# Reordering the four engines' work in a gated DeltaNet head so that the three thirds of a level stand together

**Trace summary.** How to read it: one execution, slowest core, us unless ns; L and a number is a source line. 1 busy time by engine, 2 the same in 40 slices (tenths; PEclk the granted TensorE clock), 3 DMA queues, 4 the chain that set the end, 5 groups by cost and what they waited for, 6 DMA issues and landing times.

```text
span 912.3 us, 20938 instructions; the slowest of 8 cores (906.4 to 912.3 us)
## 1 busy us (share of the span) xinstructions
PE 863.5 (95%) x8789; PEld 792.5 (87%) x8789; DVE 419.2 (46%) x1030; ACT 382.6 (42%) x940; POOL 126.4 (14%) x169
## 2 busy tenths in 40 slices
PE   4698999989999999999999999999999999999996
PEld 2598988989888898988989898888998899999996
DVE  0867430027567575776747566465223421110004
ACT  4842452153655636466463654714435202110023
POOL 2212033112131311113112130100000010000000
PEclk9899999989999999999999999999999999999999
DMA  9111254510111001110101100382796587886880
GB/s 270 46 48 47 78 165 151 165 67 24 48 47 48 23 7 48 50 49 27 35 17 49 48 5 2 102 250 66 226 321 190 168 271 245 287 285 212 293 227 26
DMA packets 32630, 107.96 MB, mean 118 GB/s; under 512 B 3672, under 2 KB 7640, under 8 KB 32152
## 3 DMA queue, kind: packets, MB, share of 16 engines
q1 hardware_dynamic: 31368, 106.08, 36.8%
q10 hardware_dynamic: 1168, 0.52, 0.2%
HBM read 103.86 MB, written 2.73 MB: 117 GB/s over the span
## 4 chain that ended last, share of the span: by engine, by line
PE 85%; DVE 4%; ACT 4%; issue 3%; DMA 2%; POOL 1%; ACTq 0%; DVEq 0%; SPq 0%; POOLq 0%
PE bank L1169 20%; PE bank L1900 17%; PE bank L350 5%; PE bank L1244 5%; PE bank L610 5%; PE bank L632 4%; PE bank L1200 2%; PE bank L1195 2%; PE bank L1198 2%; PE bank L1218 2%; PE bank L1292 2%; PE bank L1325 2%; PE bank L1322 1%; PE bank L1300 1%; PE bank L1303 1%
## 5 line engine op out<-in xcount | busy, mean ns | idle before, releaser
L1169 PE MATMUL bank<-h_hi,w_lo 128*128 128x344 f32 x384 | 137.6, 358 | 0.0
L1169 PE MATMUL bank<-h_lo,w_hi 128*128 128x344 f32 x384 | 123.2, 321 | 0.0
L1169 PE MATMUL bank<-h_hi,w_hi 128*128 128x344 f32 x384 | 123.1, 321 | 0.0
L1900 PE MATMUL bank<-normed,late_block 128*128 128x136 f32 x640 | 75.1, 279 | 1.2 <-DVE normed L2215 0.7
L1900 PEld LDWEIGHTS bank<-normed,late_block 128*128 128x128 f32 x640 | 74.4, 190 | 1.8 <-DVE normed L2215 0.9
L1169 PEld LDWEIGHTS bank<-h_hi,w_lo 128*128 128x128 f32 x384 | 72.9, 190 | 3.0 <-issue 0.2
L1169 PEld LDWEIGHTS bank<-h_lo,w_hi 128*128 128x128 f32 x384 | 73.0, 190 | 0.3 <-issue 0.2
L1169 PEld LDWEIGHTS bank<-h_hi,w_hi 128*128 128x128 f32 x384 | 72.6, 189 | 0.0
L1900 PE MATMUL bank<-u_squared,late_block 128*128 128x136 f32 x512 | 59.5, 279 | 0.0
L1900 PEld LDWEIGHTS bank<-u_squared,late_block 128*128 128x128 f32 x512 | 59.4, 190 | 0.0
L1244 PE MATMUL bank<-h_own,late_block 128*128 128x136 f32 x384 | 55.7, 286 | 0.0
(11 more groups left out here) (380 smaller groups left out, 1846.6 us busy)
## 6 DMA issues: line engine op xcount, KB each, us to landing
late_block<-in_blocks SPq DMA_DIRECT2D x130, 512.0 KB, 6.0
block<-in_blocks SPq DMA_DIRECT2D x49, 512.0 KB, 4.4
x<-in_x_cols SPq DMA_DIRECT2D x3, 1376.0 KB, 13.3
x_rows<-in_x_rows SPq DMA_DIRECT2D x8, 448.0 KB, 3.3
x_own<-in_x_cols SPq DMA_DIRECT2D x1, 544.0 KB, 11.6
out_y<-y SPq DMA_DIRECT2D x2, 272.0 KB, 2.1
state_s<-in_S SPq DMA_DIRECT2D x1, 512.0 KB, 4.2
out_S_p<-state ACTq DMA_DIRECT2D x8, 64.0 KB, 1.7
```

Source lines behind the costliest of these rows:

```text
L1169: ins = pe.matmul(bank[:, 0:GW], w[:, s, k, :], x[:, k, o], start=(k == 0 and i == 0), stop=(k == KT - 1 and i == 2))
L1900: ins = pe.matmul(bank[:, 0:OWN], w[:, k, :], rhs[:, k, :], start=(start and k == 0), stop=(stop and k == KT - 1))
```

**Old kernel.**

| | before |
|---|---|
| time, median of 3 | 912.55 us (911.12 to 914.26) |
| the profiled execution, its time / span of the slowest core | 914.03 us / 912.3 us |
| granted TensorE clock, cores | 0.985 to 0.991 |
| PE busy | 863.5 us (95%) |
| DVE / ACT / POOL busy | 419.2 / 382.6 / 126.4 us |
| stretch 485 to 535 us: PE, DVE, ACT, POOL busy | 49.21, 31.85, 28.44, 6.80 us of 50 |
| stretch 585 to 640 us (last head): PE busy, granted clock | 50.85 us of 55, 0.94 |
| PE's waits for ACT's `k_decayed` at `r` of the sample chunk (L1195), 170 to 640 us | 5.7 us in 7 waits |

**Computes.**

```python
m_kk = jnp.where(strict, jnp.einsum('nbhid,nbhjd->nbhij', kb, kc) * decay, 0.0)
a_mat = m_kk + jnp.eye(L, dtype=m_kk.dtype)
sol = lax.linalg.triangular_solve(a_mat, rhs, left_side=True, lower=True, unit_diagonal=True)
w_v, w_k = sol[..., :DV], sol[..., DV:]
...
def step(S, inp):
    wv, wk, qkx, qd, kd, gl = inp
    u = wv - jnp.einsum('bhld,bhde->bhle', wk, S)
    o = jnp.einsum('bhld,bhde->bhle', qd, S) + jnp.einsum('bhlj,bhje->bhle', qkx, u)
    S = S * gl[..., None, None] + jnp.einsum('bhld,bhle->bhde', kd, u)
    return S, o
```

**Patch.** The lists of all engines are new. In the lists of PE, the runs in which consecutive entries work on pieces of the array of one size go from 23 to 7 in `TURN` and from 21 to 8 in `LAST_TURN` (counted in the lists). No entry is added or dropped and no instruction within an entry changes. In `AFTER_TURN`, which has no such entries, a few `fill` entries move by one or two places. The GpSimd list of `TURN` stays; that of `LAST_TURN` has two entries swapped.

```diff
 TURN = {
     "pe": turn("""
-        k.0.0 r.8 gram.2 gram.1 gram.0 k.0.1 k.0.2 u.8 qb own k.0.3 s.8 k.1.0 rep.0 rep.1 u.0 k.1.1 s.0 k.1.2 r.1
-        k.1.3 u.1 k.2.0 s.1 k.2.1 v.0.0 r.2 k.2.2 u.2 z.3.0 z.3.1 z.3.2 s.2 k.2.3 e.3.0 r.3 e.3.1 e.3.2 qa v.0.1
-        u.3 z.4.2 v.0.2 z.4.1 s.3 e.4.2 z.4.0 v.0.3 e.4.1 v.1.0 r.4 z.5.2 v.1.1 e.4.0 u.4 e.5.2 v.1.2 turn.2 s.4
-        z.5.1 bc.2 z.6.2 r.5 v.1.3 u.5 v.2.0 norm_k.0 s.5 norm_k.1 z.5.0 v.2.1 r.6 e.5.1 norm_k.2 u.6 e.5.0 turn.1
-        v.2.2 s.6 turn.0 norm_q z.6.1 r.7 bc.1 z.6.0 v.2.3 vt.2 e.6.1 vt.1 u.7 e.6.0 vt.0 bc.0 kt.2 s.7 qk e.6.2
-        kt.0 kt.1"""),
+        gram.2 r.8 gram.0 gram.1 k.0.0 own k.0.1 u.8 k.0.2 s.8 k.0.3 k.1.0 rep.0 rep.1 k.1.1 u.0 k.1.2 s.0 k.1.3
+        k.2.0 r.1 k.2.1 u.1 k.2.2 s.1 v.0.0 k.2.3 r.2 z.3.0 z.3.2 z.3.1 e.3.0 e.3.2 e.3.1 qb u.2 z.4.1 z.4.2 z.4.0
+        e.4.1 e.4.2 e.4.0 v.0.1 v.0.2 s.2 z.5.2 z.5.0 z.5.1 r.3 v.0.3 u.3 v.1.0 s.3 e.5.0 e.5.2 e.5.1 v.1.1 r.4
+        turn.0 turn.2 turn.1 v.1.2 z.6.0 z.6.2 z.6.1 e.6.0 u.4 v.1.3 s.4 bc.0 norm_k.0 r.5 v.2.0 u.5 norm_k.1
+        norm_k.2 s.5 norm_q bc.2 r.6 bc.1 v.2.1 u.6 e.6.1 e.6.2 s.6 qk v.2.2 r.7 vt.1 qa vt.0 u.7 vt.2 kt.0 s.7
+        kt.2 v.2.3 kt.1"""),
     "act": turn("""
-        u.8 tap_v own place_q out.8 place_k.0 rep.0 rep.1 u.0 place_k.1 u.1 u.2 place_k.2 e.3.1 e.3.2 e.3.0 tap_k
-        decay_q u.3 high_k e.4.2 silu_v e.4.1 silu_q place_v.0 e.5.2 u.4 e.4.0 turn.2 silu_k u.5 log_k.0 log_k.1
-        place_v.1 e.5.1 log_k.2 u.6 e.5.0 turn.1 turn.0 norm_q norm_k e.6.1 qa e.6.0 u.7 decay.2 decayed_k.2
-        decay.1 e.6.2 decayed_k.0 decayed_k.1 decay.0 high_v out.7 place_v.2"""),
+        tap_v u.8 place_k.0 out.8 rep.0 rep.1 own u.0 u.1 place_k.1 place_k.2 high_k e.3.1 e.3.0 e.3.2 tap_k u.2
+        place_q e.4.2 e.4.1 e.4.0 silu_v u.3 e.5.0 e.5.1 e.5.2 place_v.0 turn.1 turn.0 turn.2 silu_k u.4 e.6.0
+        silu_q log_k.0 u.5 log_k.1 log_k.2 norm_q u.6 decay.0 decay.2 decay_q e.6.2 e.6.1 place_v.1 norm_k qa u.7
+        decay.1 decayed_k.0 decayed_k.2 decayed_k.1 high_v out.7 place_v.2"""),
     "dve": turn("""
-        r.8 gram.2 gram.1 gram.0 diagonal sum rep s.8 conv_v.1 own row.1 row.2 s.0 row.3 r.1 row.4 row.5 row.6 s.1
-        row.7 spread first_t r.2 conv_v.2 z.3.0 z.3.1 z.3.2 s.2 conv_v.3 r.3 t.4.2 t.4.1 t.4.0 conv_q z.4.2
-        conv_k.1 z.4.1 z.4.0 t.5.2 s.3 conv_k.2 r.4 z.5.2 x.2 t.5.1 conv_k.3 s.4 z.5.1 t.5.0 r.5 z.6.2 x.0 decay.2
-        x.1 s.5 z.5.0 r.6 s.6 z.6.1 r.7 decay.1 z.6.0 beta_v.2 beta_v.1 beta_v.0 decay.0 s.7 qk"""),
+        gram.2 r.8 gram.0 gram.1 diagonal sum rep conv_v.1 s.8 row.1 row.2 row.3 s.0 own row.4 row.5 r.1 row.6
+        row.7 spread s.1 first_t conv_v.2 z.3.0 z.3.2 z.3.1 conv_v.3 t.4.0 r.2 t.4.1 t.4.2 z.4.1 z.4.2 z.4.0
+        conv_k.1 t.5.0 t.5.2 t.5.1 x.1 s.2 x.0 r.3 z.5.2 z.5.0 z.5.1 s.3 x.2 conv_k.2 conv_k.3 r.4 z.6.0 conv_q
+        z.6.2 z.6.1 s.4 decay.0 r.5 s.5 r.6 decay.2 decay.1 s.6 qk r.7 beta_v.1 beta_v.0 s.7 beta_v.2"""),
...
 LAST_TURN = {
     "pe": turn("""
-        r.8 gram.0 gram.1 gram.2 qb fill.0.0 fill.0.1 u.8 fill.0.2 fill.0.3 s.8 fill.1.0 rep.0 rep.1 fill.1.1
-        fill.1.2 fill.1.3 fill.2.0 fill.2.1 u.0 fill.2.2 fill.2.3 fill.3.0 fill.3.1 fill.3.2 s.0 fill.3.3 fill.4.0
-        fill.4.1 fill.4.2 fill.4.3 r.1 z.3.0 fill.5.0 z.3.1 e.3.0 z.3.2 e.3.1 u.1 fill.5.1 fill.5.2 s.1 z.4.0
-        e.3.2 r.2 e.4.0 fill.5.3 u.2 fill.6.0 z.4.1 s.2 fill.6.1 fill.6.2 r.3 e.4.1 z.5.0 u.3 z.4.2 s.3 e.5.0
-        fill.6.3 r.4 z.5.1 fill.7.0 u.4 e.4.2 turn.0 fill.7.1 s.4 fill.7.2 e.5.1 r.5 fill.7.3 fill.8.0 u.5
-        fill.8.1 z.5.2 s.5 fill.8.2 fill.8.3 r.6 turn.1 z.6.0 e.5.2 u.6 e.6.0 fill.9.0 s.6 fill.9.1 fill.9.2 r.7
-        z.6.1 vt.0 fill.9.3 turn.2 u.7 vt.1 fill.10.0 s.7 kt.0 own kt.1 fill.10.1 fill.10.2 kt.2 fill.10.3 z.6.2
-        norm_q fill.11.0 fill.11.1 fill.11.2 fill.11.3 fill.12.0 e.6.1 fill.12.1 vt.2 fill.12.2 fill.12.3 e.6.2 qk
-        fill.13.0 fill.13.1"""),
+        r.8 gram.2 gram.0 gram.1 qb fill.0.0 u.8 fill.0.1 fill.0.2 fill.0.3 fill.1.0 s.8 fill.1.1 fill.1.2 rep.0
+        rep.1 u.0 fill.1.3 fill.2.0 s.0 fill.2.1 fill.2.2 fill.2.3 r.1 fill.3.0 fill.3.1 fill.3.2 fill.3.3 u.1
+        fill.4.0 fill.4.1 s.1 fill.4.2 fill.4.3 r.2 fill.5.0 fill.5.1 u.2 z.3.2 z.3.1 z.3.0 fill.5.2 s.2 fill.5.3
+        fill.6.0 r.3 e.3.2 e.3.1 e.3.0 fill.6.1 u.3 fill.6.2 fill.6.3 s.3 z.4.1 z.4.2 z.4.0 r.4 fill.7.0 fill.7.1
+        e.4.1 e.4.2 e.4.0 u.4 fill.7.2 fill.7.3 s.4 z.5.1 z.5.0 z.5.2 fill.8.0 r.5 own fill.8.1 u.5 fill.8.2
+        fill.8.3 fill.9.0 s.5 fill.9.1 fill.9.2 r.6 fill.9.3 e.5.0 e.5.2 e.5.1 u.6 fill.10.0 fill.10.1 fill.10.2
+        s.6 fill.10.3 turn.1 turn.0 turn.2 r.7 fill.11.0 kt.1 u.7 fill.11.1 fill.11.2 s.7 kt.2 fill.11.3 vt.0
+        fill.12.0 fill.12.1 vt.1 fill.12.2 norm_q z.6.1 z.6.0 z.6.2 e.6.1 e.6.0 e.6.2 fill.12.3 fill.13.0 vt.2
+        fill.13.1 qk kt.0"""),
...
```

More of the change, by code:

```diff
@@ L137 @@
+        fill.12.0 fill.12.1 vt.1 fill.12.2 norm_q z.6.1 z.6.0 z.6.2 e.6.1 e.6.0 e.6.2 fill.12.3 fill.13.0 vt.2
+        fill.13.1 qk kt.0"""),
     "act": turn("""
-        tap_v u.8 rep.0 fill.0 rep.1 fill.1 fill.2 out.8 u.0 fill.3 e.3.0 e.3.1 u.1 e.3.2 fill.4 e.4.0 u.2 e.4.1
-        u.3 e.5.0 fill.5 place_q u.4 e.4.2 turn.0 fill.6 e.5.1 fill.7 u.5 silu_v silu_q turn.1 e.5.2 u.6 fill.8
-        e.6.0 u.7 fill.9 turn.2 decayed_k.0 own decayed_k.1 decayed_k.2 fill.10 norm_q fill.11 e.6.1 e.6.2 decay_q
@@ L141 @@
-        out.7 fill.12 fill.13"""),
+        u.8 fill.0 out.8 rep.0 rep.1 u.0 fill.1 tap_v fill.2 place_q fill.3 u.1 fill.4 u.2 e.3.1 e.3.0 fill.5 u.3
+        e.3.2 fill.6 e.4.2 e.4.0 e.4.1 u.4 fill.7 own u.5 fill.8 e.5.1 u.6 fill.9 e.5.2 e.5.0 silu_v turn.1
+        fill.10 turn.0 turn.2 u.7 silu_q decayed_k.1 decayed_k.2 fill.11 norm_q e.6.0 e.6.1 e.6.2 decay_q fill.12
+        out.7 decayed_k.0 fill.13"""),
     "dve": turn("""
-        r.8 gram.0 gram.1 gram.2 diagonal sum rep row.1 row.2 s.8 row.3 row.4 row.5 row.6 row.7 spread s.0 first_t
@@ L144 @@
-        r.1 z.3.0 conv_v.1 z.3.1 conv_v.2 z.3.2 t.4.0 s.1 t.4.1 z.4.0 r.2 t.5.0 z.4.1 s.2 t.4.2 r.3 t.5.1 z.5.0 x.0
-        s.3 z.4.2 r.4 z.5.1 x.1 conv_v.3 s.4 r.5 t.5.2 conv_q z.5.2 x.2 s.5 r.6 z.6.0 s.6 z.6.1 r.7 fill.8 beta_v.0
-        beta_v.1 fill.9 own z.6.2 fill.10 beta_v.2 s.7 fill.11 qk fill.12"""),
+        r.8 gram.2 gram.0 gram.1 diagonal sum rep s.8 row.1 row.2 s.0 row.3 row.4 row.5 r.1 row.6 row.7 spread s.1
+        first_t r.2 conv_q z.3.1 z.3.0 s.2 z.3.2 r.3 conv_v.1 t.4.0 t.4.1 t.4.2 s.3 z.4.1 z.4.2 r.4 z.4.0 conv_v.2
@@ L147 @@
+        t.5.2 t.5.0 t.5.1 s.4 z.5.1 z.5.0 r.5 z.5.2 own x.1 x.2 s.5 x.0 fill.8 r.6 conv_v.3 s.6 fill.9 r.7 fill.10
+        s.7 beta_v.0 beta_v.1 fill.11 z.6.1 z.6.0 z.6.2 beta_v.2 qk fill.12"""),
     "pool": turn("""
-        identity.3.0 identity.3.1 identity.4.0 identity.4.1 identity.3.2 identity.4.2 unit_q decayed_q"""),
+        identity.3.0 identity.3.1 identity.3.2 identity.4.0 identity.4.1 identity.4.2 unit_q decayed_q"""),
 }
@@ L152 @@
         r.8 fill.13.2 fill.13.3 u.8 fill.14.0 fill.14.1 s.8 fill.14.2 fill.14.3 u.0 fill.15.0 s.0 fill.15.1
[L153 to L156, removed]
+        fill.15.2 r.1 fill.15.3 fill.16.0 u.1 fill.16.1 s.1 fill.16.2 r.2 fill.16.3 fill.17.0 u.2 fill.17.1 s.2
+        fill.17.2 fill.17.3 r.3 fill.18.0 fill.18.1 u.3 fill.18.2 s.3 fill.18.3 fill.19.0 r.4 fill.19.1 fill.19.2
+        u.4 fill.19.3 s.4 fill.20.0 fill.20.1 r.5 fill.20.2 fill.20.3 u.5 fill.21.0 fill.21.1 s.5 fill.21.2
+        fill.21.3 r.6 fill.22.0 fill.22.1 u.6 fill.22.2 s.6 fill.22.3 fill.23.0 r.7 fill.23.1 fill.23.2 u.7
         fill.23.3 s.7"""),
     "act": turn("""
-        u.8 out.8 u.0 fill.14 fill.15 u.1 fill.16 u.2 fill.17 u.3 fill.18 u.4 fill.19 fill.20 u.5 fill.21 u.6
+        u.8 out.8 u.0 fill.14 fill.15 u.1 fill.16 u.2 u.3 fill.17 fill.18 u.4 fill.19 u.5 fill.20 u.6 fill.21
         fill.22 u.7 fill.23 out.7"""),
     "dve": turn("""
-        r.8 s.8 fill.13 s.0 fill.14 r.1 s.1 fill.15 r.2 s.2 r.3 s.3 r.4 s.4 r.5 s.5 r.6 s.6 r.7 s.7"""),
+        r.8 s.8 fill.13 s.0 fill.14 r.1 fill.15 s.1 r.2 s.2 r.3 s.3 r.4 s.4 r.5 s.5 r.6 s.6 r.7 s.7"""),
     "pool": [],
```

**Outcome.** The kernel now needs 1.1% less time.

The changed kernel takes 902.74 us (median of 4, 900.46 to 903.86); the kernel before took 912.55 us (911.12 to 914.26). The ratio is 0.9886 with a 95% interval of 0.9864 to 0.9907: faster by 1.1%, about 10 us, a small gain that is clear of the interval. A further run of the kernel before, at 932.29 us, fell in a disturbed state, and all times and ratios here leave such runs out.

A forecast was written before the change was run, and what follows sets the result against it. PE was taken to bound the heads' turns. 25 us from fewer runs, less 5.6 for new waits, plus 3 from `k_decayed`, made 22 us, thus 890 us, shaded to 893 for unseen waits; range 884 to 905.

The forecast's parts named there:

- PE bounds the heads' turns: From 485 to 535 us PE is busy 49.21 of 50 us; only shorter PE work or fewer PE waits can gain.
- A run costs 0.2 us beyond its work: Small-piece matmuls in the heads' turns: 16 runs fewer save 3.2 us a turn, the last head 2.6, together 25 us.
- waits about 0.15 us per level: In levels 3 and 4, e could start 0.82 us after z, whose PE work takes 0.69: some 0.15 us twice a turn.
- PE's wait for ScalarE's `k_decayed`: At a turn's start, 5.7 us in all should halve, as ScalarE has one read-out left, not three: 3 us saved.
- New waits: e directly after z in levels 3 and 4, with in-order delays behind VectorE's convolutions: 0.7 us a turn, 5.6 in eight.
- The rival, bursts behind VectorE's long steps: Grouped thirds reach VectorE and ScalarE in bursts; four 1 us waits in each of eight turns give 920 us; slower: 0.06.

**Why the prediction was right, and what its sum left out.**

**The main cause, shown.** The change is faster because PE switches less often between matmuls on small pieces of its array and matmuls on all of it: 16 runs of small pieces fewer in each of seven turns and 13 fewer in the last head. With six runs per turn put back alone, in PE's list, the kernel took 920.4 us and the seven turns grew by 15.9 us without stops and half clock, of which 11.4 us are the runs, 0.27 us each. The stage of the heads, with the time that PE stands still inside an entry (stops) and half of its time at half clock taken off, went from 463.2 to 436.8 us, 26.4 us less, or 0.21 us for each of the 125 runs. Fewer waits are not the reason: those for other engines were 7.8 to 8.1 us a core before and 7.7 to 8.5 us after. On the slowest core 15.8 us of the gain were given back: before, 1.5 us of stops and 6.8 us at half clock cost 4.9 us; after, 10.4 us of stops and 20.5 us at half clock cost 20.7 us. What remains is 10.7 us, and the kernel gained about 10.

**PE bounds the heads' turns, so only shorter work of PE or fewer waits can gain.** This held. The other engines' busy times hardly moved (VectorE 419.2 to 414.0 us, ScalarE 382.6 to 381.9).

**A run costs 0.2 us beyond its work, 25 us in all.** Right: 26.4 us for 125 runs is 0.21 us each, and head 1's turn, 3.3 us shorter (54.1 to 50.8) with 16 runs fewer, says the same. The price was read from starts in one timeline, an entry of 0.09 us and an exit of 0.08, and the slower scan step behind a run. The runs of levels 5 and 6 that were put back cost more, 0.27 to 0.30 us each; why those differ was not isolated. The Trainium skill, in "TensorEngine Tiling (Array Packing)", under "Key Properties", says that changing the tiling mode drains TensorE; by that rule the trace agrees, with 0.31 us for one third of level 5 alone and 0.68 us for three together.

**`e` (the second product of a level) directly behind `z` (the first) waits about 0.15 us per level.** Right: 0.87 us from `z`'s start to `e`'s, of which PE's own work is about 0.7.

**PE's wait for ScalarE's `k_decayed` at each turn's start halves, which saves 3 us.** Wrong: 5.7 us became 5.4. ScalarE has one read-out left behind the last transpose instead of two and a copy of the inverse, but PE's list now has one `gram` third between that transpose and the step that waits, where it had a whole projection piece (read from the lists; no run isolates it).

**New waits cost 5.6 us in all.** This is the step that failed. The price of grouping was looked for in waits for VectorE and ScalarE, and PE's waits for other engines hardly changed (7.8 us to 8.2 us a core, the medians); the price was at PE's own supply of instructions, for which the sum had no term. Packets of 16 KB, 256 instructions, bring PE its program, and none followed another in under 3.27 us. A level of 288 such instructions takes 1.7 us, more than a block; where PE has used up what it has before the next block is there, it stands still until 1.3 to 1.5 us after the packet's end. That gives 1 to 3 us per stop, 10.4 us on the slowest core. Behind the longer stops the granted clock goes to its 1.2 GHz level, in one case for 12.5 us of work at 0.50 after 3.05 us of standing still, which costs again half of that time. Neither is in a sum made from durations of entries and the waits of other engines.

That the supply is the cause is shown by moving nothing but the block boundaries: 128 instructions added where PE is idle took the changed kernel from 902.7 to 912.9 us (1.0% by the ratios to the kernel before), 256 instructions, a whole block, left it at 902.4 us, and 128 in the kernel before moved it by 0.17% (0.05 to 0.30%). The stops kept their place in the count of matmuls and moved in the work, and with the same work the time at half clock on the slowest core went from 20.5 to 37.5 us. The Trainium skill, in "Runtime: NRT & Kernel Launch", under "Instruction fetch mechanics", says that instructions are fetched in blocks of 16 KiB (256 instructions) while the current one is executed, and that crossing a boundary is mostly hidden. The size agrees with the packets of the trace; "mostly hidden" holds for the kernel before (at most 2.2 us a core) and not for the changed one, where the measurement decides.

**The forecast as a whole.** 893 us with 884 to 905 was given, 902.7 us measured, inside and near the upper end. The gain from the runs was as forecast (26.4 us against 25); the 5.6 us set against it were too much for waits for other engines, the 3 us from `k_decayed` did not come, and a loss of 15.8 us came that had no term, so half of the forecast gain of 22 us was left. That the time still fell inside the range is in part luck: the same lists with 128 instructions more at the start take 912.9 us, outside it, and nothing in the forecast told the two apart. The rival, bursts behind VectorE's long steps with 920 us, did not come about: the waits for VectorE's `z` are 0.2 us on core 0.

**What stays open.** Why the same stop is 1.0 us on one core and 3.1 on another was not isolated; at the last head's stop the weights' transfers run at 0.97 of the DMA engines' time on core 0 (598 to 602 us), and a packet that queues behind them would come late, but no run here took them away. On core 0 the packet started 0.7 us after PE had stopped; on core 7, where that stop is 1.0 us, it had started at 592.4 us, 2.4 us before the stop. How far ahead of their use PE gets its blocks is open too: ahead of three stops of the slowest core the packets were 4.7 to 8.8 us apart, so the floor of 3.27 us alone does not set them. Nor was the time without any stops measured; the 436.8 us without stops and half clock are worked out, not run.

**What to carry to other kernels.**

Grouping matmuls by the piece size of the array was worth 0.2 to 0.3 us of PE time here for each run saved; count the runs in the program order and price them from the distances between starts. Then check the instruction density: where 256 of PE's instructions (128 matmuls with their loads) are used in under about 3.3 us (an estimate, from the closest two packets that were seen, 3.27 us; no run tested it as a threshold), look for stops charged to "issue" and a lower clock behind them. Not every such stretch has one: level 4 of head 1 ran through in 1.67 us. This kernel changed by 1% from 128 instructions added at its start, so compare two versions by their stage time without stops and half clock before a small difference is believed.

**What the runs showed of the hardware that was not expected.**

- PE's time depended on where 256-instruction blocks fall in the work: 902.7, 912.9 and 902.4 us with 0, 128 and 256 instructions added at the start.
- In 2,999 intervals (200 to 680 us, eight kernels of eight cores) no two packets of PE's instruction queue started less than 3.27 us apart, and 90% of 203 stops ended 1.26 to 1.54 us after a packet's end.
- Giving a burst more room on both sides (4.4 us in place of 2.3 between levels 3 and 4) did not help, 904.1 us; one level alone, 288 instructions, holds more than a block.
- Half clock followed the stop of 3.1 us at 602 us on core 0 (12.5 us at 0.50) and not every stop: on core 7 the stop at the same matmul lasted 1.0 us, and full clock followed (1.00 from 600 to 606 us).
